# Order of the high and low weight matmuls in the up layers of a two-block transformer kernel

## The chip, the cores and the metric

One core of one Trainium2 chip runs the whole program. The metric is device time of one execution in microseconds. Times of three executions of the kernel before lie between 1669.1 and 1670.73 us.

## What is computed

Two blocks of two layers each work on one sequence of 256 tokens and width 1024. They hold a delta-rule mixer, a sparse attention, a spatial gating unit, a stick-breaking attention, and six feed-forward layers. The change touches only the first product of these six layers, which the kernel calls the up layers:

```python
def squared_relu_mlp(h, w_up, w_down):            # mlp0, mlp1: w_up is 1024 x 4096
    return jnp.square(jax.nn.relu(h @ w_up)) @ w_down

def swiglu(h, w_in, w_out):                       # ffn00, ffn01, ffn10, ffn11: w_in is 1024 x 5632
    gu = h @ w_in
    gate, up = jnp.split(gu, 2, axis=-1)
    return (jax.nn.silu(gate) * up) @ w_out
```

All of it is float32. The kernel keeps that accuracy with split operands: a float32 number is a rounded high part plus a low part, and a product is high times high, low times high and high times low.

## The kernel before, in words

The weights of all products lie in memory as one stream of 266 panels of 128 x 2048 numbers (1 MB). SyncE loads them into a ring of four raw buffers. For each half of a panel ScalarE rounds the raw numbers into `w_hi` (L1571, counted by the semaphore `hi_ready`) and VectorE subtracts to get `w_lo` (L2236, counted by `lo_ready`). Both are double buffered by panel. TensorE counts `w_used` with the last matmul of a panel, and that frees the buffers for the panel after next.

In the up layers the weights are the stationary operand, so the result comes out transposed. One panel is eight blocks of contraction (`k`) by two column blocks (`c`), that is 16 stationary blocks of 128 x 128. `multiply_turned` (L657) multiplies each high block with 512 columns, the high and the low activations side by side (L675), and each low block with the 256 columns of the high activations (L681). Both go to the same bank of PSUM, `bank[c]`: the low product is added to its first 256 columns. A stationary block is loaded anew for every matmul.

For a whole panel the order is 16 high matmuls (eight with the first half of the panel, eight with the second) and then 16 low ones. At the start of each up layer (`enter`, L754 to L760) the halves of panels 0 and 1 come singly: eight high, eight low, with the transposes of the second half of the layer's input (`norm_batch`, L719) between the first and the second call. In ffn00 panel 2 is split in the same way around the matmul at L783, which waits for GpSimd. There are 26 such half calls and 107 whole panels, together 1920 high and 1920 low matmuls.

While TensorE is at panel b, the other two engines finish panel b - 1 and prepare b + 1. When `w_used` says that b - 1 is done, ScalarE copies the upper half of its sums (L1677), VectorE adds the lower half (L2318) and scales it, and then the two split the first half of panel b + 1, apply the activation, and split the second half (`body` in the functions of ScalarE and VectorE). So `lo_ready` of a panel comes one chain of work after the end of the panel two before it.

Of the kernel before, what the change touches and what calls it, by code (L numbers as in the profile page):

```python
# [26 lines left out]
P = 128  # L27
T = 256
# [116 lines left out]
def build(nc, dram, layers=LAYERS):  # L145
# [45 lines left out]
    with ExitStack() as ctx:  # L191
# [3 lines left out]
        def sem(name):  # L195
            return ctx.enter_context(nc.semaphore(name))
# [157 lines left out]
        lo_ready = sem("lo_ready")  # L354
# [265 lines left out]
        def _(pe):  # L620
# [36 lines left out]
            def multiply_turned(q, b, bs, halves=(0, 1)):  # L657

                panel = q.panel + b
                slot = (q.panel + bs) % 2  # L660
                bank = acc[(q.block + bs) % 2]
                for s in halves:
                    if s == 0:

                        if bs >= 2:
                            free, before, each = read[q.name]
                            pe.wait_ge(free, before + each * (b - 1))
                        else:
                            free, count = readers[q.block + bs - 2]
                            pe.wait_ge(free, count)  # L670
                    pe.wait_ge(hi_ready, 2 * panel + s + 1)
                    for k in range(4 * s, 4 * s + 4):
                        for c in range(2):
                            cols = slice(k * T + c * P, k * T + (c + 1) * P)
                            pe.matmul(bank[c], w_hi[:, slot, cols], h_both[:, :, k, :], start=(k == 0), stop=False)  # L675
                for s in halves:
                    pe.wait_ge(lo_ready, 2 * panel + s + 1)
                    for k in range(4 * s, 4 * s + 4):
                        for c in range(2):
                            cols = slice(k * T + c * P, k * T + (c + 1) * P)  # L680
                            done = pe.matmul(bank[c][:, 0:T], w_lo[:, slot, cols], h_hi[:, k, :], start=False, stop=(k == 7))  # L681
                if 1 in halves:
                    done.then_inc(w_used, 1)
# [59 lines left out]
            def enter(layer, q, b_hi=h_hi, b_lo=h_lo):  # L743

                t0 = at[layer][0]
                if at[layer][1] == 0:
                    pe.wait_ge(warm_set, 1)
                    warm_up(9)
                if layer not in early:
                    norm_batch(layer, 0)  # L750
                if at[layer][1] == 0:
                    warm_up(9)
                pe.wait_ge(t_lo, t0 + 1)
                if q.turned:  # L754
                    multiply_turned(q, 0, 0, halves=(0,))
                    norm_batch(layer, 1)
                    multiply_turned(q, 1, 1, halves=(0,))
                    pe.wait_ge(t_lo, t0 + 2)
                    multiply_turned(q, 0, 0, halves=(1,))
                    multiply_turned(q, 1, 1, halves=(1,))  # L760
                    return
                multiply(q, 0, 0, 0, 0, h_hi, h_lo, halves=(0,))
                norm_batch(layer, 1)
                multiply(q, 0, 0, 0, 0, h_hi, h_lo, halves=(1,))
                pe.wait_ge(t_lo, t0 + 2)
                if layer == "kv" and early_norm(layer):
                    norm_batch(early_norm(layer), 0)
                multiply(q, 0, 0, 0, 1, h_hi, h_lo)
                if at[layer][1] == 0:
                    pe.wait_ge(const_loaded, 32)  # L770
# [2564 lines left out]
```

## Time and profile before

| | us |
|---|---|
| median of three executions | 1669.51 |
| the profiled execution | 1669.44 |
| its span, first to last instruction | 1666.7 |
| TensorE busy with matmuls | 1637.9 |
| weight loads (beside matmuls) | 1376.4 |
| VectorE busy | 1085.9 |
| ScalarE busy | 932.7 |

The span leaves out 2.7 us that lie around it in the execution's own time. Matmuls overlap in the profile: the duration of one is a modelled latency, and what a matmul costs is the step from its start to the start of the next one. A row of n merged matmuls is read as (length - duration of one) / (n - 1).

### The profile page before, as it was taken

Reading aid. Unit: us, or ns where it says so; the run is one execution under the profiler, and the core shown is the slowest. Engines: PE = TensorE matmul, PEld = TensorE weight load, DVE = VectorE, ACT = ScalarE, POOL = GpSimd, SP = SyncE. Lnnn points to the kernel's source line nnn. Section 1 sums busy time; section 2 is a strip of 40 time slices with the busy share of each in tenths; the row PEclk is TensorE's granted clock in tenths of the full one; section 3 lists DMA queues with packets and bytes.
Section 4 is the critical chain, followed back from the end, with each engine's and each line's share of the span. In section 5 each row is a group of like instructions: output and inputs, shape, how many; then the busy total and the mean of one; then the engine's idle time right before and its main releaser. Section 6 shows DMA issues by size and latency. Waiting matters only on the chain.

```text
span 1666.7 us, 25902 instructions
## 1 busy us (share of the span) xinstructions
PE 1637.9 (98%) x9664; PEld 1376.4 (83%) x9664; DVE 1085.9 (65%) x1552; ACT 932.7 (56%) x1425; POOL 88.3 (5%) x124
## 2 busy tenths in 40 slices
PE   8999999999999999999999999999999999999998
PEld 6788888887668888888888888888888888678886
DVE  5867776445867755577654666775577755777754
ACT  5643665354866644566445636654476545866543
POOL 1422000001000000200001000000010000000000
PEclk9999999999999999999999999999999999999999
DMA  7422455573214554545557444555545555235552
GB/s 275 149 103 76 169 186 202 177 279 137 100 51 161 192 198 160 211 179 199 189 201 263 168 163 166 201 186 202 206 169 195 185 216 179 96 125 201 185 202 101
DMA packets 41346, 291.78 MB, mean 175 GB/s; under 512 B 4880, under 2 KB 5040, under 8 KB 6832
## 3 DMA queue, kind: packets, MB, share of 16 engines
q1 hardware_dynamic: 40000, 282.49, 47.1%
q0 software_dynamic: 1120, 7.88, 1.3%
q8 instruction: 57, 0.93, 0.2%
q10 hardware_dynamic: 144, 0.26, 0.0%
q14 instruction: 25, 0.20, 0.0%
HBM read 289.57 MB, written 1.05 MB: 174 GB/s over the span
## 4 chain that ended last, share of the span: by engine, by line
PE 89%; DVE 4%; ACT 3%; issue 1%; DMA 1%; POOL 1%; SPq 0%; POOLq 0%; ACTq 0%; DVEq 0%
PE ps L675 26%; PE ps L681 13%; PE ps L644 13%; PE ps L652 13%; PE ps L645 13%; PE ps L1097 2%; PE ps L719 1%; DVE w_lo L2236 1%; DMA raw<-in_stream 1%; PE ps L896 1%; PE ps L897 1%; PE ps L905 1%; PE ps L1389 1%; ACT w_hi L1571 0%; PE ps L1315 0%
## 5 line engine op out<-in xcount | busy, mean ns | idle before, releaser
L2236 DVE TENSOR_TENSOR w_lo<-raw,w_hi 128x1024 fp32r<-128x1024 f32 x516 | 613.2, 1216 | 273.3 <-ACT w_hi L1571 273.1
L1571 ACT ACTIVATE w_hi<-raw 128x1024 fp32r<-128x1024 f32 x516 | 518.6, 1039 | 304.3 <-PE ps L652 289.3
L675 PE MATMUL ps<-h_both,w_hi 128*128 128x512 f32 x1920 | 462.9, 392 | 3.3 <-DVE h_both L2250 2.5
L675 PEld LDWEIGHTS ps<-h_both,w_hi 128*128 128x128 f32 x1920 | 352.3, 188 | 73.2 <-DVE h_both L2250 3.9
L644 PE MATMUL ps<-w_hi,hid_hi 128*128 128x512 f32 x660 | 257.8, 391 | 0.2 <-ACT w_hi L1571 0.2
L645 PE MATMUL ps<-w_hi,hid_lo 128*128 128x512 f32 x660 | 256.9, 389 | 0.0
L681 PEld LDWEIGHTS ps<-h_both,w_lo 128*128 128x128 f32 x1920 | 247.8, 191 | 10.4
L681 PE MATMUL ps<-h_both,w_lo 128*128 128x256 f32 x1920 | 251.0, 283 | 0.0
L2318 DVE TENSOR_TENSOR tm<-ps,tm 128x512 f32<-128x512 f32 x120 | 82.9, 691 | 154.3 <-ACT tm L1677 153.9
L652 PE MATMUL ps<-w_lo,hid_hi 128*128 128x512 f32 x660 | 177.6, 389 | 0.0
L1677 ACT ACTIVATE tm<-ps 128x512 f32<-128x512 f32 x120 | 71.7, 598 | 178.7 <-PE ps L681 178.7
L644 PE MATMUL ps<-w_hi,h_both 128*128 128x512 f32 x368 | 147.4, 401 | 1.8 <-ACT w_hi L1571 1.8
L644 PEld LDWEIGHTS ps<-w_hi,hid_hi 128*128 128x128 f32 x660 | 123.9, 188 | 25.8 <-ACT w_hi L1571 0.6
L652 PEld LDWEIGHTS ps<-w_lo,hid_hi 128*128 128x128 f32 x660 | 123.9, 188 | 25.8
L645 PEld LDWEIGHTS ps<-w_hi,hid_lo 128*128 128x128 f32 x660 | 123.9, 188 | 25.3
L645 PE MATMUL ps<-w_hi,h_both 128*128 128x512 f32 x368 | 143.6, 390 | 0.0
L652 PE MATMUL ps<-w_lo,h_both 128*128 128x512 f32 x368 | 98.8, 390 | 0.7 <-DVE w_lo L2236 0.7
L644 PEld LDWEIGHTS ps<-w_hi,h_both 128*128 128x128 f32 x368 | 69.1, 188 | 18.4 <-DVE h_both L2250 2.9
L652 PEld LDWEIGHTS ps<-w_lo,h_both 128*128 128x128 f32 x368 | 69.0, 188 | 15.8 <-DVE w_lo L2236 1.1
L645 PEld LDWEIGHTS ps<-w_hi,h_both 128*128 128x128 f32 x368 | 69.2, 188 | 13.6 <-issue 0.2
L1693 ACT ACTIVATE hid_hi<-inner 128x256 f32 (+3 forms) x120 | 57.0, 475 | 19.9 <-DVE inner L2334 14.6
L1582 ACT ACTIVATE h_both<-ps,norm_t 128x256 fp32r<-128x256 f32 x80 | 31.4, 476 | 59.2 <-PE ps L719 59.2
(358 smaller groups left out, 1393.0 us busy)
## 6 DMA issues: line engine op xcount, KB each, us to landing
raw<-in_stream SPq DMA_DIRECT2D x265, 1024.0 KB, 4.7
ns_w<-in_ns_w POOLq DMA_DIRECT2D x1, 4096.0 KB, 15.5
ln_rows<-in_ln_rows POOLq DMA_DIRECT2D x2, 1024.0 KB, 9.8
const<-in_const SPq DMA_DIRECT2D x1, 1044.0 KB, 11.6
x_sb<-in_x SPq DMA_DIRECT2D x2, 512.0 KB, 6.0
raw<-in_stream SPq DMA_DIRECT2D x2, 512.0 KB, 7.6
out<-x_row SPq DMA_DIRECT2D x3, 256.0 KB, 2.4
row<-in_fin_rows SPq DMA_DIRECT2D x1, 512.0 KB, 17.8
```

The costliest lines, as they stand in the source:

```text
L644: pe.matmul(bank[tt], a_hi[:, k_at + k, rows], hi, start=(k == 0), stop=False)
L645: pe.matmul(bank[tt], a_lo[:, k_at + k, rows], hi, start=False, stop=False)
L652: done = pe.matmul(bank[tt], a_hi[:, k_at + k, rows], lo, start=False, stop=(k == q.kt - 1))
L675: pe.matmul(bank[c], w_hi[:, slot, cols], h_both[:, :, k, :], start=(k == 0), stop=False)
L681: done = pe.matmul(bank[c][:, 0:T], w_lo[:, slot, cols], h_hi[:, k, :], start=False, stop=(k == 7))
L1097: done = pe.matmul(ps[half(c), bank, u * 64:(u + 1) * 64], lhs[half(c), u, :], rhs(c, u), start=(u == 0), stop=True, skip_group_check=True)
L1571: act.activation(w_hi[:, static % 2, part], raw[:, static % RING, part], ACT.Copy).then_inc(hi_ready, 1)
L1582: done = act.activation(h_hi[:, k, :], tps[:, f, :], ACT.Copy, scale=scale)
L1677: act.activation(tm[:, 0, :].rearrange("p (c t) -> p c t", t=T), two[bank][:, :, T:], ACT.Copy).then_inc(low_sums, 1)
L1693: act.activation(hid_hi2[:, bass.ds(b * width, width)], inner[:, bs % 2, 0:width], ACT.Copy).then_inc(t_hi, 1)
L2236: dve.tensor_tensor(w_lo[:, static % 2, part], raw[:, static % RING, part], w_hi[:, static % 2, part].bitcast(F32), ALU.subtract).then_inc ...
L2318: dve.tensor_tensor(by_tile(tm[:, 1, :]), two[bank][:, :, 0:T], by_tile(tm[:, 0, :]), ALU.add).then_inc(hid_sum, 1)
```

## The change

Within each half of a panel, high and low matmuls alternate block by block, and the wait for the low weights of the half moves ahead of its first high matmul. No instruction is added or taken away but for the order.

```diff
                     pe.wait_ge(hi_ready, 2 * panel + s + 1)
+                    pe.wait_ge(lo_ready, 2 * panel + s + 1)
                     for k in range(4 * s, 4 * s + 4):
                         for c in range(2):
                             cols = slice(k * T + c * P, k * T + (c + 1) * P)
                             pe.matmul(bank[c], w_hi[:, slot, cols], h_both[:, :, k, :], start=(k == 0), stop=False)
-                for s in halves:
-                    pe.wait_ge(lo_ready, 2 * panel + s + 1)
-                    for k in range(4 * s, 4 * s + 4):
-                        for c in range(2):
-                            cols = slice(k * T + c * P, k * T + (c + 1) * P)
                             done = pe.matmul(bank[c][:, 0:T], w_lo[:, slot, cols], h_hi[:, k, :], start=False, stop=(k == 7))
                 if 1 in halves:
                     done.then_inc(w_used, 1)
```

## Rows read from the trace of the kernel before

**Rows 1.** The page: busy time and share by engine, granted clock by slice, the chain.
```profile
PE 1637.9 (98%) x9664; PEld 1376.4 (83%) x9664; DVE 1085.9 (65%) x1552; ACT 932.7 (56%) x1425; POOL 88.3 (5%) x124
...
PEclk9999999999999999999999999999999999999999
...
PE 89%; DVE 4%; ACT 3%; issue 1%; DMA 1%; POOL 1%; SPq 0%; POOLq 0%; ACTq 0%; DVEq 0%
```
**Rows 2.** The page's groups of the two matmuls: count, busy, mean ns, idle before.
```profile
L675 PE MATMUL ps<-h_both,w_hi 128*128 128x512 f32 x1920 | 462.9, 392 | 3.3 <-DVE h_both L2250 2.5
...
L681 PE MATMUL ps<-h_both,w_lo 128*128 128x256 f32 x1920 | 251.0, 283 | 0.0
```
**Rows 3.** Timeline of TensorE, mlp0, one settled panel: start, length, group.
```profile
200.48 3.82 PE L675 MATMUL ps<-h_both,w_hi 128*128 128x512 f32 x16
204.13 2.08 PE L681 MATMUL ps<-h_both,w_lo 128*128 128x256 f32 x16
```
**Rows 4.** Timeline of TensorE in narrow windows, last high matmul, first low ones.
```profile
198.34 0.39 PE L675 MATMUL ps<-h_both,w_hi 128*128 128x512 f32 x1
198.57 0.28 PE L681 MATMUL ps<-h_both,w_lo 128*128 128x256 f32 x1
...
198.68 0.40 PE L681 MATMUL ps<-h_both,w_lo 128*128 128x256 f32 x2
...
198.80 0.40 PE L681 MATMUL ps<-h_both,w_lo 128*128 128x256 f32 x2
```
**Rows 5.** Timeline, mlp0: the low run's weight loads, then six high matmuls.
```profile
203.91 2.09 PEld L681 LDWEIGHTS ps<-h_both,w_lo 128*128 128x128 f32 x16
...
206.05 1.55 PE L675 MATMUL ps<-h_both,w_hi 128*128 128x512 f32 x6
```
**Rows 6.** Timeline, sparse attention: loads of 128 columns before matmuls of 32.
```profile
423.40 1.86 PEld L1369 LDWEIGHTS ps<-ns_kct,ns_qt 128*128 128x128 f32 x16 [0.76 <-issue]
```
**Rows 7.** Timeline of TensorE, mlp0_down: first 512-column matmuls after a low run.
```profile
267.28 0.40 PE L644 MATMUL ps<-w_hi,hid_hi 128*128 128x512 f32 x1
...
267.75 0.39 PE L644 MATMUL ps<-w_hi,hid_hi 128*128 128x512 f32 x1
...
268.89 0.39 PE L645 MATMUL ps<-w_hi,hid_lo 128*128 128x512 f32 x1
```
**Rows 8.** Timeline, ffn01: first half of panel 3's low weights, panel 3's matmuls.
```profile
1033.41 1.22 DVE L2236 TENSOR_TENSOR w_lo<-raw,w_hi 128x1024 fp32r<-128x1024 f32 x1
...
1034.05 2.68 PE L675 MATMUL ps<-h_both,w_hi 128*128 128x512 f32 x11
```
**Rows 9.** Timeline, start of mlp0: low weights of panel 0, matmuls, what follows.
```profile
175.77 2.36 DVE L2236 TENSOR_TENSOR w_lo<-raw,w_hi 128x1024 fp32r<-128x1024 f32 x2
175.88 2.08 PE L675 MATMUL ps<-h_both,w_hi 128*128 128x512 f32 x8
177.81 1.11 PE L681 MATMUL ps<-h_both,w_lo 128*128 128x256 f32 x8
...
179.38 1.09 PE L719 MATMUL ps<-const,x_sb 128*128 128x128 f32 x8 [0.47 <-DVE x_sb L2276]
```
**Rows 10.** Timeline, ffn01, settled: chain from a panel's end to low weights.
```profile
1089.72 3.82 PE L675 MATMUL ps<-h_both,w_hi 128*128 128x512 f32 x16
...
1091.81 1.22 DVE L2236 TENSOR_TENSOR w_lo<-raw,w_hi 128x1024 fp32r<-128x1024 f32 x1
...
1093.33 1.23 DVE L2236 TENSOR_TENSOR w_lo<-raw,w_hi 128x1024 fp32r<-128x1024 f32 x1
...
1095.29 0.86 PE L675 MATMUL ps<-h_both,w_hi 128*128 128x512 f32 x3
```
**Rows 11.** Timeline, ffn00: panel 2's low weights, its first half, the matmul behind.
```profile
695.24 4.81 DVE L2236 TENSOR_TENSOR w_lo<-raw,w_hi 128x1024 fp32r<-128x1024 f32 x4 [0.26 <-ACT w_hi L1571]
...
696.25 2.00 PE L675 MATMUL ps<-h_both,w_hi 128*128 128x512 f32 x8
...
700.25 0.70 PE L783 MATMUL ps<-rms_diag,const 128*128 128x256 f32 x2 [1.05 <-POOL rms_diag L3086]
```

## The prediction

> **What bounds the kernel now.** I read the page first. TensorE is busy for 98% of the span, at the full granted clock in every slice, and the chain that ends last runs on it for 89% [rows 1]. So whatever changes the pace of TensorE changes the time, and work of other engines matters only where TensorE waits for it. Next come the groups of the two matmuls that the change reorders: 1920 high and 1920 low ones, with almost no idle time ahead of them [rows 2]. Their durations overlap, so I go to the timeline for steps from start to start. One settled panel runs from 200.48 to 206.05, that is 5.57 us for 16 high and 16 low matmuls or 347.9 ns for a pair [rows 3, 5]. There are 1920 pairs, 668 us of the span; one nanosecond per pair is 1.9 us.
>
> Now how a pair divides. From the first low matmul at 204.13 to the next panel's first high at 206.05 are 1.92 us for 16, so a low matmul takes 120 ns in its run [rows 3, 5]. Its 256 columns at 2.4 GHz are 106.7 ns. The high ones take (204.13 - 200.48) / 16 = 228 ns for 213.3 ns of columns [rows 3]. Both lose some 14 ns. What could lose them is the weight load: the 16 loads of a low run come at (2.09 - 0.19) / 15 = 127 ns on average, one long high step included, so one load per matmul and no more ahead [rows 5]. A stream with matmuls of only 32 columns, where nothing but the load can count, steps at (1.86 - 0.19) / 15 = 111 ns by its loads [rows 6]. So a load needs about 111 ns, a low matmul offers it about 107 ns of cover, and a high one 213.
>
> **The crossings** are the only places where the new order can be seen beforehand. The step from the first low matmul after a high run to the second is 198.68 - 198.57 = 0.11 us, the next one 0.12 [rows 4]: a low matmul right behind a high one is about 7 ns cheaper than one in a run. That is for the change. Against it stands the other crossing: the first five steps of high matmuls after a low run average (1.55 - 0.39) / 5 = 232 ns [rows 5], while a settled high step is 227: the 16 steps of 228 give it, once five of 232 are taken out. In the down layer the same crossing gives (268.89 - 267.28) / 7 = 230 ns over seven [rows 7], though other data and another bank are in play, so the extra 5 ns belong to the crossing and not to the bank that is being read out.
>
> **Part one, the alternation.** Nothing is added; every pair becomes two crossings. The trace has no single low matmul between two high ones, so I bound both steps. The low step lies between 113 (the first after a high run, 106.7 + 7 by rows 4) and 120 (a run). The high step lies between 227 (settled) and 235, the mean of the first two behind a low run, (267.75 - 267.28) / 2 [rows 7]. The pair is then between 340 and 355 ns, against 347.9 now.
> I take the lower end, 340. The 113 ns were measured in exactly the new position, behind one high matmul whose 213 ns had covered the load. The extra in the high steps comes behind a run in which loads and matmuls had fallen in step with each other at the load's pace; one low matmul alone gives the loads no time to fall behind, since the 113 ns still hold a load of 111 [rows 6]. This is a choice and not a reading: the rows fix the ends only. Sum: (340 - 347.9) x 1920 = **-15.2 us**; at the other end (355 - 347.9) x 1920 = +13.6 us.
>
> The Trainium skill has a rule that speaks against any gain, in TensorE: Matmul & The Clock Gate, under Part 3, The mechanism: weight loads overlap running matmuls only when they go to another row group. By it neither order would hide a load, and the pair would stay at 347.9. Here loads and matmuls use all rows and still run beside each other, since a low step of 120 ns is far below a load of 111 and columns of 107 in sequence [rows 3, 6]; so I don't follow it.
>
> **Part two, the waits.** The wait for the low weights of a half now stands ahead of its high matmuls. Queued behind it on TensorE are all matmuls of the half, and behind those the whole kernel.
> In the settled state it costs nothing. After a panel's end at 1089.72 the first half of the next panel's low weights is done at 1091.81 + 1.22 = 1093.03 and the second at 1094.56; the first is wanted at 1095.29, the second eight pairs later at 1098.0 [rows 10]. The cover is 2.3 us and 3.4 us. If panels shrink by 0.13 us it shrinks by as much.
> At the start of a layer the chain is behind. In ffn01 the low weights of panel 3 are done at 1033.41 + 1.22 = 1034.63, and its high matmuls began at 1034.05 [rows 8]. The order before needed them 3.7 us later. I find the same 0.6 us in four of six layers (mlp0, mlp1, ffn01, ffn11); in ffn10 they come just in time, and in ffn00 the matmul at L783 waits for GpSimd anyway. A wait costs the lateness (0.58), some 0.05 for the release, and a slow restart: the first step after a wait is about 2.08 - 0.39 - 6 x 0.23 = 0.31 us instead of 0.23 [rows 9], so 0.7. If panels 2 and before are faster, the weights are later by another 0.13. Four times 0.8 is 3.2 us.
> At the start of mlp0 the low weights of panel 0 are done at 175.77 + 1.18 = 176.95, and TensorE began at 175.88 [rows 9]: a wait of 1.1 us. Of this the transposes at L719 give back 0.47, which they waited for VectorE [rows 9], leaving 0.6. In ffn00 the half at 696.25 would wait 0.2 us for the first of four splits that began at 695.24 (695.24 + 1.22 = 696.46), and that is wholly covered by the 1.05 us at L783 [rows 11]. Elsewhere panels 0 to 2 have their low weights in time or short of it by under 0.1 us; I put 0.2 us for all of them. The waits sum to 3.2 + 0.6 + 0.2 = **+4.0 us**, between +2.5 (if the later panels' slack takes some of it back) and +6 (if a late start delays the split of the next panel too). They can't be below nothing: a wait is only added.
> No DMA moves. SyncE loads a panel when `lo_ready` of an older one has come, and that count is made as before. `w_used` still goes with a panel's last matmul.
>
> **Sum.** -15.2 + 4.0 = -11.2 us on the profiled execution's 1669.4, which is 0.1 from the median of 1669.5: **1658 us**.
>
> **The rivals.**
> A: the pair keeps its pace. The 14 ns that both kinds of matmul lose may belong to every change of weights, whatever stands beside it. Then a pair is 227 + 120 = 347 (or 234 + 113, what the low step gains the high step loses), -0.9 x 1920 = -1.7, and the waits are left: 1669.4 - 1.7 + 4.0 = 1671.7. For it: the loss is nearly the same for 256 and 512 columns [rows 3]. Against: the 113 of rows 4.
> B, on the slow side: each low matmul throws the high one out of its settled pace, and the next low comes before it is back. Steps of 232 to 235 with 117 to 120 give 349 to 355, so +2.1 to +13.6, with the waits 1675.5 to 1687. It decides as soon as the pair is above 347.6 ns, where with the waits the time is 0.2% up. For it: the five steps of rows 5 and the seven of rows 7, that is, more than one high matmul is needed to settle.
> C: TensorE fetches more than one load ahead. A load would hide behind the high matmul two back, and the low step falls to its columns. No row has a low step under 113, so its columns alone bound it: 106.7 + 226.7 = 333, (333 - 347.9) x 1920 = -28.6, with the waits 1645. Against it: one load per matmul in rows 5.
> The skill's page on TensorE says in its table that the queue pulls loads ahead within a reorder window of 64, and under Back-to-back issue gap that a matmul takes its columns plus 2.5 ns; that would be 216 + 109 = 325 ns, an estimate of -40 us in all. The settled high step of 227 ns does not agree [rows 3].
>
> **How the numbers follow.** Forecast (pair 340 to 343) 0.42, its own range 1655.5 to 1664; rival A (344 to 347.6) 0.27; rival B 0.27; rival C 0.04. The range reaches from the forecast's end to most of B: 1655 to 1683. A measurement of this kernel tells about 0.2% (3.3 us) from no change: below 1666.2 is faster, above 1672.8 slower. Faster has the forecast and C: 0.46. Same has most of A and the low end of B: 0.25. Slower has most of B and the upper end of A: 0.29.
>
> **What would show it.** In the timeline of the changed kernel a settled panel of 16 pairs should take 5.44 us (A: 5.55, B: 5.58 to 5.68, C: 5.33), and a low step 113 ns. The waits of TensorE should name VectorE's `w_lo` at L2236 ahead of L675, five times, of 0.6 to 1.1 us, and nowhere in the settled panels. The forecast is wrong if the high steps stay at 232 or more, or if `w_lo` stands in the waits once for every panel.

## The result and the profile after

The changed kernel is slower: 1679.8 us in the median of six executions against 1669.4, ratio 1.0065 with a 95% interval of 1.0055 to 1.0074. Its profiled execution took 1678.53 us, 9.1 more than the one of before. The page of its profile, the lines that answer to [rows 1, 2]:

```profile
PE 1645.9 (98%) x9664; PEld 1372.1 (82%) x9664; DVE 1086.7 (65%) x1552; ACT 932.7 (56%) x1425; POOL 88.3 (5%) x124
...
PE 89%; DVE 5%; ACT 4%; issue 1%; POOL 1%; ACTq 0%; POOLq 0%; DVEq 0%
...
L676 PE MATMUL ps<-h_both,w_hi 128*128 128x512 f32 x1920 | 679.0, 399 | 7.0 <-DVE w_lo L2232 3.7
L677 PE MATMUL ps<-h_both,w_lo 128*128 128x256 f32 x1920 | 537.7, 280 | 0.0
```

L676 is the high matmul (L675 before), L677 the low one (L681), L2232 the split on VectorE (L2236). TensorE is still the bound, and it is busy for 8 us more. The busy sums of the two groups can't be compared with [rows 2], since durations overlap and the two kinds now alternate. One wait is new, and the view of waits of TensorE (sum in us, times, longest) has it whole:

```profile
PE ps L676 <- DVE w_lo L2232: 3.7, 6, 1.3
```

The rest is in the steps. The timeline of TensorE in ffn01, settled (start, length, group), to be held against [rows 3, 4, 5]:

```profile
1090.72 0.40 PE L676 MATMUL ps<-h_both,w_hi 128*128 128x512 f32 x1
1090.96 0.28 PE L677 MATMUL ps<-h_both,w_lo 128*128 128x256 f32 x1
1091.08 0.40 PE L676 MATMUL ps<-h_both,w_hi 128*128 128x512 f32 x1
1091.32 0.28 PE L677 MATMUL ps<-h_both,w_lo 128*128 128x256 f32 x1
1091.43 0.40 PE L676 MATMUL ps<-h_both,w_hi 128*128 128x512 f32 x1
1091.66 0.28 PE L677 MATMUL ps<-h_both,w_lo 128*128 128x256 f32 x1
1091.78 0.40 PE L676 MATMUL ps<-h_both,w_hi 128*128 128x512 f32 x1
```

No high step is 0.227 any more: 0.24, 0.24 and 0.23, with low steps of 0.12, 0.11 and 0.12. Three pairs take 1.06 us, 353.3 ns each, and the same three follow again and again. The same view in ffn10 shows another pace:

```profile
1290.86 0.39 PE L676 MATMUL ps<-h_both,w_hi 128*128 128x512 f32 x1
...
1291.20 0.40 PE L676 MATMUL ps<-h_both,w_hi 128*128 128x512 f32 x1
...
1291.55 0.39 PE L676 MATMUL ps<-h_both,w_hi 128*128 128x512 f32 x1
...
1291.89 0.40 PE L676 MATMUL ps<-h_both,w_hi 128*128 128x512 f32 x1
...
1292.24 0.39 PE L676 MATMUL ps<-h_both,w_hi 128*128 128x512 f32 x1
```

Four pairs in 1.38 us; over a panel it is 5.547 us, 346.7 ns a pair. High matmuls in windows of 50 us, one in each up layer in the order mlp0, mlp1, ffn00, ffn01, ffn10, ffn11 (window, length, busy time of the high matmuls with their count, busy time of their weight loads with theirs, granted clock, DMA share, GB/s):

```profile
212.00:262.00 50.00, 50.00 (x142) 26.53 (x142) 1.00 0.52 189
542.00:592.00 50.00, 50.00 (x142) 26.52 (x143) 1.00 0.53 189
730.00:780.00 50.00, 50.00 (x142) 26.57 (x142) 1.00 0.53 189
1060.00:1110.00 50.00, 50.00 (x143) 26.55 (x142) 1.00 0.52 182
1270.00:1320.00 50.00, 50.00 (x146) 27.08 (x145) 1.00 0.53 190
1520.00:1570.00 50.00, 50.00 (x143) 26.63 (x142) 1.00 0.53 189
```

Five layers run 142 or 143 pairs in 50 us, ffn10 runs 146, at the full granted clock (1.00). So a settled panel takes 5.653 us in five layers and 5.547 in one, where it took 5.567 before.

The sum closes on the span, which grew by 10.0 us (1666.7 to 1676.7); the time grew by only 9.1, since 1.8 us of it lie around the span now and 2.7 did before. In the five layers with the longer step 78 settled panels cost 0.086 us more each, +6.7. In ffn10 18 of them gain 0.02, -0.4. The start of mlp0 and the first four panels of each layer take 4.7 more in all. Of these 3.6 are the waits: 3.7, less the 0.47 at the transposes of mlp0 that is gone [rows 9], plus five slow restarts of 0.08. The other 1.1 lie in the same panels, which alternate too, and aren't divided further. The mixer ahead of mlp0 happened to end 0.9 us earlier in this execution (its last two matmuls start at 174.34, before at 175.27). That is 10.1 against 10.0 measured.

### The profile page after: what moved, and what is told of

It is laid out like the page before. It is cut to its first block, busy times and chain, and to the rows that moved or that the text cites. A ratio compares the mean times of both kernels' runs of the same rounds, so it can differ in the third digit from the quotient of the medians.

```text
span 1676.7 us, 26122 instructions
## 1 busy us (share of the span) xinstructions
PE 1645.9 (98%) x9664; PEld 1372.1 (82%) x9664; DVE 1086.7 (65%) x1552; ACT 932.7 (56%) x1425; POOL 88.3 (5%) x124
## 4 chain that ended last, share of the span: by engine, by line
PE 89%; DVE 5%; ACT 4%; issue 1%; POOL 1%; ACTq 0%; POOLq 0%; DVEq 0%
PE ps L676 25%; PE ps L644 13%; PE ps L652 13%; PE ps L645 13%; PE ps L677 13%; PE ps L1093 2%; DVE w_lo L2232 1%; PE ps L715 1%; PE ps L892 1%; PE ps L893 1%; PE ps L901 1%; ACT w_hi L1567 1%; PE ps L1385 1%; PE ps L1311 0%; ACT ns_p L2098 0%
## 5 line engine op out<-in xcount | busy, mean ns | idle before, releaser
L2232 DVE TENSOR_TENSOR w_lo<-raw,w_hi 128x1024 fp32r<-128x1024 f32 x516 | 613.9, 1217 | 271.7 <-ACT w_hi L1567 271.4
L676 PE MATMUL ps<-h_both,w_hi 128*128 128x512 f32 x1920 | 679.0, 399 | 7.0 <-DVE w_lo L2232 3.7
L677 PE MATMUL ps<-h_both,w_lo 128*128 128x256 f32 x1920 | 537.7, 280 | 0.0
L676 PEld LDWEIGHTS ps<-h_both,w_hi 128*128 128x128 f32 x1920 | 360.5, 188 | 98.8 <-issue 7.2
L677 PEld LDWEIGHTS ps<-h_both,w_lo 128*128 128x128 f32 x1920 | 362.3, 189 | 0.1
```

The costliest lines, as they stand in the source:

```text
L2232: dve.tensor_tensor(w_lo[:, static % 2, part], raw[:, static % RING, part], w_hi[:, static % 2, part].bitcast(F32), ALU.subtract).then_inc ...
```

## The experiments

Before them I held two theories of the pace. One: pairs have two ways to settle, and the stall ahead of panel 3 put five of six layers into the slower one, which ffn10, without that stall, escaped. (It is a stall for late low weights of 0.55 to 0.57 us in four layers; in ffn00 TensorE waits 0.87 us there for `tm` of VectorE, as it waited 0.80 before.) The other: 353.3 ns is what pairs cost, and the waits or the layer have no part in it. A third candidate, that the waits are most of the loss, was to be excluded first.

**The wait alone.**

```diff
                     pe.wait_ge(hi_ready, 2 * panel + s + 1)
+                    pe.wait_ge(lo_ready, 2 * panel + s + 1)
                     for k in range(4 * s, 4 * s + 4):
...
                 for s in halves:
-                    pe.wait_ge(lo_ready, 2 * panel + s + 1)
                     for k in range(4 * s, 4 * s + 4):
```

> The order of before (whole panels: 16 high, 16 low), with the wait for a half's low weights moved ahead of its high matmuls as in the change. Nothing else differs. If the pace of the pairs is what costs (theory), the wait alone adds the 3.7 us that TensorE waited for w_lo in the changed kernel, less what other waits give back: 1672 to 1673.5, and settled panels keep 5.57 us. If the waits are the cost (rival), it is as slow as the changed kernel, 1678 to 1680.

Measured: 1672.2 us, ratio 1.0025 (1.0015 to 1.0035), profiled 1672.9. The waits are those of the changed kernel to the digit:

```profile
PE ps L676 <- DVE w_lo L2236: 3.7, 6, 1.3
```

Settled panels keep 5.567 us. So the wait costs 3 to 4 us (3.2 in the median), and the remaining two thirds of the loss are the order itself: the changed kernel, run again on the same chip (below), is 5.2 us slower in the median than the wait alone.

**Pairs only after the first panels.** Panels 0 to 5 (in ffn00 0 to 6) keep the order and waits of before. The part of the edit that calls the panels is shown; with `paired=True` `multiply_turned` does what the change does, else what it did before.

```diff
-                with pe.Fori(0, turns) as i:
+                for b in range(first, first + RING):
+                    multiply_turned(up, b, b)
+                with pe.Fori(1, turns) as i:
                     for k in range(RING):
-                        multiply_turned(up, first + RING * i + k, first + k)
+                        multiply_turned(up, first + RING * i + k, first + k, paired=True)
                 for b in range(rest, up.blocks):
-                    multiply_turned(up, b, b)
+                    multiply_turned(up, b, b, paired=True)
```

> The order and the waits of before in each up layer's first panels (0 to 5, in ffn00 0 to 6), pairs as in the change from there on: 83 of 120 panels, where the low weights are 2 us early, so no stall for them anywhere. Theory (pairs can settle in two ways, 346.7 or 353.3 ns, and the stall in panel 3 put five of six layers into the slow one): without the stall 346.7, so 83 x 16 x (346.7 - 347.9) = -1.6 us, 1667 to 1668.5. Rival (353.3 is what pairs cost, and ffn10 was an exception): +5.4 ns x 1328 = +7.2 us, 1676 to 1677, with settled panels of 5.65 us.

Measured: 1675.3 us, ratio 1.005 (1.0033 to 1.0067). TensorE never waits for `w_lo` in an up layer, and yet all six layers, ffn10 too, settle at 5.65 us a panel. The timeline where the first pair follows a low run, in mlp0:

```profile
210.09 0.52 PE L685 MATMUL ps<-h_both,w_lo 128*128 128x256 f32 x3
210.45 0.40 PE L677 MATMUL ps<-h_both,w_hi 128*128 128x512 f32 x1
210.69 0.28 PE L679 MATMUL ps<-h_both,w_lo 128*128 128x256 f32 x1
210.81 0.40 PE L677 MATMUL ps<-h_both,w_hi 128*128 128x512 f32 x1
211.04 0.28 PE L679 MATMUL ps<-h_both,w_lo 128*128 128x256 f32 x1
211.16 0.40 PE L677 MATMUL ps<-h_both,w_hi 128*128 128x512 f32 x1
```

Starts of high matmuls at 210.45, 210.81, 211.16: the slow cycle is there from the first pair, without a stall. That the stall causes it is refuted. The rival's settled panels of 5.65 us are there, and its 1676 to 1677 lies within the interval (1674.5 to 1680.2).

**The changed kernel again.**

> The changed kernel once more, unchanged. Theory: each layer's settled panels again take either 5.55 us or 5.65 us, nothing between; if the way they settle hangs on a few ns at the last stall, some layer differs from the first profile. Rival (each layer has its own fixed pace): ffn10 5.55 us, the five others 5.65 us, as before. Time 1677.5 to 1684.

Measured: 1677.4 us, ratio 1.0054 (1.0037 to 1.0071). The same windows of 50 us, for ffn00, ffn01 and ffn10:

```profile
730.00:780.00 50.00, 50.00 (x143) 26.61 (x142) 1.00 0.51 182
1060.00:1110.00 50.00, 50.00 (x145) 27.00 (x144) 1.00 0.52 190
1270.00:1320.00 50.00, 50.00 (x146) 27.01 (x145) 1.00 0.54 189
```

This time ffn01 is in the quicker cycle as well, with its stall in panel 3 as before: settled panels of 5.547 us, where the first profile had 5.65. So the pace doesn't belong to the layer. One program has two paces, and a layer keeps the one into which it falls; 0.106 us for each of 18 settled panels, 1.9 us, hang on it in a layer of 22. The paces can explain only a part of the spread of this kernel's times, 1676.6 to 1684.4 over ten executions: all six layers in the slower one would make the first profile's 1678.5 into 1680.4, by estimate. The execution of 1684.4, of which there is no profile, had a mean granted clock of 0.997, the other nine 0.999 or 1.0; with the wait alone, too, the longest execution (1677.1) has the lowest clock, 0.994.

**Runs of two, four and eight** of one kind in turn, n in the diff against the changed kernel.

```diff
-                    for k in range(4 * s, 4 * s + 4):
-                        for c in range(2):
+                    order = [(k, c) for k in range(4 * s, 4 * s + 4) for c in range(2)]
+                    for at_ in range(0, 8, n):
+                        for k, c in order[at_:at_ + n]:
...
                             pe.matmul(bank[c], w_hi[:, slot, cols], h_both[:, :, k, :], start=(k == 0), stop=False)
+                        for k, c in order[at_:at_ + n]:
...
                             done = pe.matmul(bank[c][:, 0:T], w_lo[:, slot, cols], h_hi[:, k, :], start=False, stop=(k == 7))
```

> The changed kernel with two high and then two low matmuls in turn instead of one and one: half as many crossings. From the crossings of before: high 233 and 236, low 113 and 119, that is 701 ns for two pairs or 350.5 per pair, +2.6 ns x 1920 = +5 us, and the early waits +3: 1677 to 1678. If the pace depends on settling only, it is a cycle of its own between 346.7 and 353.3 per pair: 1670 to 1683. If the waits alone cost, 1678 to 1680 whatever the order.

> The changed kernel with four high and four low in turn. If every return to a low run costs what the crossings of before cost (27 ns more on the highs, 7 less on the lows), a pair takes 346.7 + 20 / 4 = 351.7 and a panel 5.63 us; then the runs of two should have been at 356, and they were at 348.3. If short runs settle into cycles of their own, 5.55 to 5.60 us a panel. Early waits of 3 us on top: 1671 to 1682.

> The changed kernel with eight high and eight low in turn, one half of a panel each. Eight are long enough for both kinds to settle in the trace of before (highs after five steps), so the crossing price should hold: a pair takes 346.7 + 20 / 8 = 349.2, a panel 5.59 us, and with the early waits 1669.4 + 2.2 + 3.1 = 1674.7. If it is 5.57 or less, the crossing's price isn't fixed even here.

Measured: 1673.2 us in the median with ratio 1.0028 (1.0018 to 1.0038) for two; in one execution each 1677.3 for four and 1674.4 for eight. Settled panels, from first high matmul to first high matmul in the timeline: 5.573, 5.613 and 5.587 us. For eight the price of a crossing held (5.59 expected). For four the pair takes 350.8 ns, near the 351.7 that the price gives. For two it did not hold: 348.3 ns a pair, not 350.5 or more. The runs of two in mlp0:

```profile
250.15 0.63 PE L677 MATMUL ps<-h_both,w_hi 128*128 128x512 f32 x2
250.61 0.40 PE L680 MATMUL ps<-h_both,w_lo 128*128 128x256 f32 x2
250.84 0.63 PE L677 MATMUL ps<-h_both,w_hi 128*128 128x512 f32 x2
```

Two pairs in 0.69 to 0.70 us. Fewer crossings aren't steadily better, so a crossing has no price that holds for short runs; one in turn and two in turn fall into cycles of their own.

**Pairs entered from settled highs.** This tests the step on which my number rested: behind a settled high, one low matmul of 113 ns, and the next high at 227.

```diff
                     pe.wait_ge(hi_ready, 2 * panel + s + 1)
+                    if s == 1 and 0 in halves:
+                        pe.wait_ge(lo_ready, 2 * panel + 1)
                     for k in range(4 * s, 4 * s + 4):
                         for c in range(2):
                             cols = slice(k * T + c * P, k * T + (c + 1) * P)
                             pe.matmul(bank[c], w_hi[:, slot, cols], h_both[:, :, k, :], start=(k == 0), stop=False)
+                            if s == 1 and 0 in halves:
+                                j = k - 4
+                                cols = slice(j * T + c * P, j * T + (c + 1) * P)
+                                pe.matmul(bank[c][:, 0:T], w_lo[:, slot, cols], h_hi[:, j, :], start=False, stop=False)
-                for s in halves:
+                for s in halves[-1:]:
                     pe.wait_ge(lo_ready, 2 * panel + s + 1)
```

> In whole panels: eight high matmuls with the first half, then eight pairs of one high (second half) and one low (first half), then eight low (second half); half calls as before. No low weight is wanted before 1.8 us into a panel, so no new wait. The pairs are entered from settled high steps of 227 ns, which the changed kernel and the late pairs never offered. The step of the prediction that is tested: one low matmul behind a settled high one costs 113 and leaves the next high at 227, pair 340. If so, a panel takes 8 x 227 + 27 + 8 x 340 + 8 x 120 = 5.52 us, -5 us in all, 1664. If a single low matmul is enough to unsettle the high steps, the second pair is already at 346.7 or 353.3 and a panel takes 5.57 to 5.63 us: 1669 to 1675.

Measured: 1672.5 us, ratio 1.0018 (1.0009 to 1.0028), settled panels of 5.607 us. The timeline in mlp0; the row of nine holds the eight highs and the first of the pairs, which starts at 222.33 + 2.22 - 0.40 = 224.15:

```profile
222.33 2.22 PE L677 MATMUL ps<-h_both,w_hi 128*128 128x512 f32 x9
224.39 0.28 PE L681 MATMUL ps<-h_both,w_lo 128*128 128x256 f32 x1
224.50 0.40 PE L677 MATMUL ps<-h_both,w_hi 128*128 128x512 f32 x1
224.73 0.28 PE L681 MATMUL ps<-h_both,w_lo 128*128 128x256 f32 x1
224.85 0.40 PE L677 MATMUL ps<-h_both,w_hi 128*128 128x512 f32 x1
225.09 0.28 PE L681 MATMUL ps<-h_both,w_lo 128*128 128x256 f32 x1
225.21 0.40 PE L677 MATMUL ps<-h_both,w_hi 128*128 128x512 f32 x1
```

The first low step is 224.50 - 224.39 = 0.11, as in [rows 4]. The very next high takes 0.23 and the one after it 0.24: 233 and 241 ns to the nanosecond in the trace. One low matmul is enough to unsettle the highs, and with the 117 and 120 that follow they are the same three pairs as in the changed kernel. The step is refuted.

**Longer low matmuls.** Why does it unsettle them? My theory was that 256 columns give the next load a few nanoseconds too little; then a somewhat longer low matmul would settle. The low matmul got 512 columns (both halves of the activations, written like the high one with `bank[c]` and `h_both[:, :, k, :]`), and in whole panels 264, 272, 288, 320, 384 and 448. For these `wide` is the number, in half calls 256, and `h_flat` is `h_both` as one row of columns:

```diff
-                            done = pe.matmul(bank[c][:, 0:T], w_lo[:, slot, cols], h_hi[:, k, :], start=False, stop=(k == 7))
+                            done = pe.matmul(bank[c][:, 0:wide], w_lo[:, slot, cols], h_flat[:, k * T:k * T + wide], start=False, stop=(k == 7))
```

> The changed kernel, its low matmuls with the same 512 columns as the high ones (the product of low and low is added to the second half of the bank, more than the kernel needs). If the alternation as such unsettles the steps, both stay at 230 to 240 ns and a pair takes 460 to 475. If the cause is that 256 columns give the next load too little time, every step settles at 227 and a pair takes 453.4, a panel 7.25 us. Time 1669 + 1920 x 105.5 ns + 3 = 1875.

> The changed kernel; in whole panels the low matmul has 264 columns instead of 256 (the 8 more are the next block's and add a wrong product to 8 columns of the bank's second half). Question: how long must the low matmul be for the steps to settle. Settled means 227 + (264 / 2.4 + 13.3 = 123) = 350 ns a pair (or 227 + 117 = 344, if a lone low one pays 1/16 of its columns as the 113 of 256 did), a panel 5.60 (5.50); still unsettled means 353.3 + 3.3 = 356.7 and 5.71 us with high steps of 232 to 241. My theory, that a low matmul of 256 columns gives the load too little time by a few ns only, expects settling at one of these four widths; the rival, that any step shorter than a high one unsettles, at none of them.

> The same with 272 columns. Settled: 227 + 126.7 = 353.3 (or 227 + 120.4 = 347), a panel 5.65 (5.55) us. Unsettled: 353.3 + 6.7 = 360, 5.76 us.

> The same with 288 columns. Settled: 227 + 133.3 = 360 (or 227 + 127.5 = 354), a panel 5.76 (5.67) us. Unsettled: 353.3 + 13.3 = 366.7, 5.87 us.

> The same with 320 columns. Settled: 227 + 146.7 = 373.3 (or 227 + 141.7 = 368), a panel 5.97 (5.89) us. Unsettled: 353.3 + 26.7 = 380, 6.08 us. With 512 the steps were settled, so if none of the four widths settles the bound lies between 320 and 512.

> As the runs with wider low matmuls, 384 columns. Up to 320 the high step never came back to 227 (233 at 320). If a low step longer than some width lets the load keep up, this one settles: 226.7 + 384 / 2.4 + 13.3 = 400 ns a pair, a panel 6.40 us. If it is the unequal length that costs, the high step stays near 233: 406.7 and 6.51 us.

> The same with 448 columns. Settled 226.7 + 200 = 426.7, a panel 6.83 us; unequal length costs: 433.3 and 6.93 us.

And, to tell the shortness from the inequality, with 320 columns in both:

```diff
-                            pe.matmul(bank[c], w_hi[:, slot, cols], h_both[:, :, k, :], start=(k == 0), stop=False)
-                            done = pe.matmul(bank[c][:, 0:T], w_lo[:, slot, cols], h_hi[:, k, :], start=False, stop=(k == 7))
+                            if len(halves) == 2:
+                                pe.matmul(bank[c][:, 0:wide], w_hi[:, slot, cols], h_flat[:, k * T:k * T + wide], start=(k == 0), stop=False)
+                            else:
+                                pe.matmul(bank[c], w_hi[:, slot, cols], h_both[:, :, k, :], start=(k == 0), stop=False)
+                            done = pe.matmul(bank[c][:, 0:wide], w_lo[:, slot, cols], h_flat[:, k * T:k * T + wide], start=False, stop=(k == 7))
```

> Whole panels with 320 columns in the high matmul too (the high product of the other 192 columns is left out), so high and low alternate with equal length. If unequal length costs, both settle at 320 / 2.4 + 13.3 = 146.7, a pair 293.3 and a panel 4.69 us. If any step shorter than 512 columns fails to settle, a pair takes 300 or more and a panel 4.80 us.

Measured, one execution each; a pair is a settled panel of the timeline divided by 16, the loss is what it takes beyond its columns at 2.4 GHz. Two values are two layers of one execution:

| high + low columns | time, us | pair, ns | loss, ns |
|---|---|---|---|
| 512 + 256 (the change) | 1678.5 | 353.3, 346.7 | 33.3, 26.7 |
| 512 + 264 | 1680.5 | 352.9 | 29.6 |
| 512 + 272 | 1689.0 | 356.7, 360.0 | 30.0, 33.3 |
| 512 + 288 | 1698.6 | 363.3, 364.4 | 30.0, 31.1 |
| 512 + 320 | 1724.6 | 380.0 | 33.3 |
| 512 + 384 | 1778.6 | 406.7, 413.3 | 33.3, 40.0 |
| 512 + 448 | 1824.5 | 437.8 | 37.8 |
| 512 + 512 | 1869.6 | 453.3 | 26.7 |
| 320 + 320 | 1584.3 | 293.3 | 26.7 |

Three timelines of mlp0 beside each other, 512 + 512, then 512 + 320, then 320 + 320:

```profile
250.43 0.39 PE L676 MATMUL ps<-h_both,w_hi 128*128 128x512 f32 x1
250.66 0.39 PE L677 MATMUL ps<-h_both,w_lo 128*128 128x512 f32 x1
250.89 0.39 PE L676 MATMUL ps<-h_both,w_hi 128*128 128x512 f32 x1
```

```profile
250.29 0.40 PE L678 MATMUL ps<-h_both,w_hi 128*128 128x512 f32 x1
250.53 0.31 PE L679 MATMUL ps<-h_both,w_lo 128*128 128x320 f32 x1
250.67 0.40 PE L678 MATMUL ps<-h_both,w_hi 128*128 128x512 f32 x1
```

```profile
250.05 0.31 PE L679 MATMUL ps<-h_both,w_hi 128*128 128x320 f32 x1
250.20 0.31 PE L682 MATMUL ps<-h_both,w_lo 128*128 128x320 f32 x1
250.34 0.31 PE L679 MATMUL ps<-h_both,w_hi 128*128 128x320 f32 x1
```

The high step is 0.23 beside a low matmul of 512 columns and 0.24 (233 ns) beside one of 320, while the low step of 320 takes 0.146 both times, 13.3 ns over its columns and so settled. With 320 in both, a pair is 0.29 us. Even 448 columns, 187 ns in which a load of 111 [rows 6] has ample room, leave the pair unsettled, and equal ones of 320 settle. So the theory of the short load falls. What the costly runs have in common is that long and short matmuls alternate, though the quicker cycle of 512 + 256 loses no more than equal lengths do.

One thing changes together with the length in these runs: the high matmul of an unequal pair reads its columns in two pieces of 256 and the low one in a single piece, while the two of an equal pair read theirs alike. The kernel before speaks against this as the cause. Behind a low run the first five steps of 512 columns are 233, 236, 228, 233 and 231 ns in the up layer, where they lie in two pieces, and 234, 235, 229, 232 and 231 in mlp0_down [rows 7], where they lie in one. Equal lengths read in unlike ways were not run in turn.

## Why the prediction was wrong

**Where it held.** TensorE is the bound, and the pace of a pair decides, 1.9 us for each nanosecond. The waits were put at 4.0 us (2.5 to 6): the trace shows 3.7 in six waits where five were named (the sixth, 0.16 in ffn00, had been put at 0.2 and covered, and the wait at L783's matmul did fall from 1.1 to 0.6), and the wait alone measured 3 to 4. The 1.1 us at the start of mlp0 were 1.27, of which the transposes gave back their 0.47 as said. In settled panels the low weights come in time. The measured 1679.8 lies within the range of 1655 to 1683, but that range held gains and losses alike, so it bears out no mechanism.

**The step that failed** is the choice of the lower end in part one: a high step of 227 and a low one of 113, 340 ns in all. The two ends for a pair, 340 and 355, were right, and the measured 353.3 lies by the upper one. The upper end of the high step, 235, was too low, though: in the slower cycle it is 241, 236 and 233, 236.7 in the mean. That the pair still came to lie under 355 is luck, since the low step is 116.7 in the mean and not 120. Part one was put at -15.2 us; measured against the wait alone, the order costs 5.2 us (1677.4 and 1672.2, on one chip). I argued that one low matmul gives the loads no time to fall behind. The entry from settled highs shows the contrary: the next high takes 233. The 113 of [rows 4] was no saving that one may count per matmul. In the cycle of the changed kernel a low step of 113 does stand, one in three, and the highs around it take 236 and 233. The five steps of [rows 5] and the seven of [rows 7] showed that several highs must follow one another before their step settles, and the alternation never gives two in a row; they were the nearest rows for the high step and I set them aside.

**The reading under it** was wrong too. I took the load of 111 ns against a cover of 107 for the reason of the 14 ns. But equal matmuls of 320 and of 512 columns lose the same 13.3 ns each, and 512 + 448, where every load has cover, loses most but one. The loss of a settled step is the same for each of these float32 matmuls with its load, as rival A said, whatever its length; that the change of weights is what costs it isn't shown (the warm-up matmuls, at the end, speak against it). What A missed is that the alternation of unequal ones adds to it in all cycles but the quicker one. A smaller slip: the forecast's own range began at 1655.5, where 340 ns with the least waits of 2.5 give 1656.7.

**Rival B** describes what came: 349 to 355 ns, more than one high matmul needed to settle, 1675.5 to 1687. Its chance of 0.27 was too low against the 0.42 of a number whose high step no row showed behind a low matmul. Not foreseen by any case is that there are two paces. In the quicker one the pair takes 346.7, as in rival A, and the whole program would come to about A's 1671.7; this is an estimate, for no profiled execution had all six layers in that cycle.

**What stays open**: the mechanism by which unequal lengths in turn cost 3 to 13 ns per pair, and what puts a layer into one cycle or the other. A stall before the pairs is not enough for the quicker one (mlp0, mlp1 and ffn11 had it and stayed slow in both profiles). Nor is it needed, for ffn10 never had it and was quick in both. Yet, entered without one, from a low run or from settled highs, the pairs were slow in all twelve layers seen. No order that was run beats the kernel before: its 16 + 16 is at 347.9 ns, and 346.7, if it could be had at will, would give 2.3 us, some 0.14%, less than the 3.2 that the early waits cost.

## What to carry to other kernels

Before matmuls are put in a new order, look for rows with just that neighbourhood; a cheap step at a crossing may be paid back in the steps that follow, so a crossing is priced over all steps until the pace has settled again, on both sides. Matmuls with equal numbers of moving columns in long runs keep the best pace that every layer here kept, and alternating unequal ones is to be measured over a whole settled stretch, in more than one layer and more than one profile. A wait moved ahead of work is priced by its lateness at the start of each layer, not by the settled state, and that sum came out well.

## What the runs showed of the hardware

With one weight load of 128 columns per matmul and equal lengths, a settled float32 step is the columns at 2.4 GHz plus 13.3 ns, for 256, 320 and 512 columns alike (120, 146.7, 226.7). The Trainium skill, in TensorE: Matmul & The Clock Gate, Back-to-back issue gap, gives columns plus 2.5 ns for matmuls alone and says that in a stream with loads both set the step. The warm-up matmuls of bfloat16 (L740) in the kernel before come to the first figure although they too have a load each. In their second run of nine a step is (2.11 - 0.38) / 8 = 0.216 us for 512 columns:

```profile
6.64 1.72 PEld L740 LDWEIGHTS ps<-junk 128*128 128x128 bf16 x9
6.75 2.11 PE L740 MATMUL ps<-junk 128*128 128x512 bf16 x9
```

So a load for every matmul doesn't by itself cost 13.3 ns; that price goes with float32, whose loads at L675 and L681 also last 186 to 192 ns in the profile against 98 for these. Whether it lies in the loads or in the moving columns isn't shown.

Unequal lengths in turn lose 29.6 to 40 ns a pair instead of 26.7, with one exception (26.7 in the quicker cycle of 512 + 256). But for 264 columns, the steps repeat within a nanosecond or two in cycles of one to a few pairs, and the same instructions in the same program can keep either of two cycles for a whole layer.
